# A hybrid decoder layer: ten x tiles turned by DMAs instead of TensorE, six of them normed later, first loads in another order

### What does this kernel compute?

```python
h = rmsnorm(x, g_pre_mix)                       # x * rsqrt(mean(x*x) + eps) * g
proj = jnp.einsum('bld,dn->bln', h, w_in)
u_pool, q, k, v, g_ret, g_a, g_r = jnp.split(proj, _split_points(IN_SPLITS), axis=-1)
...
q = rotary(q.reshape(B, L, N_HEADS, DK), pos)
k = rotary(k.reshape(B, L, N_HEADS, DK), pos) * (DK ** -0.5)
...
R = R * g_c[None, :, None, None] + \
    jnp.einsum('bhjd,bhjv->bhdv', kc * zeta[None, :, :, None], vc)
```

### What was edited?

- The ten loop tiles are turned by transposing DMAs on SyncE's queue (`dma_start_transpose`, bf16, straight into hT), not by TensorE. VectorE scales a tile by its root and by g in one instruction, with g spread to all partitions (GX), and ScalarE's scaling pass is gone.
- One x buffer takes the place of three. Tile 7 is normed during the key projections, 8 to 10 during the M blocks, and 11 to 16 inside the first head pair: their loads go through GpSimd's queue, each after the scaling of the tile before it, and the gate weights of the first head pair (whose memory they share) are loaded after them.
- First loads: 32 columns of the small table come first; the rest of it and the rotary table of the context tiles wait for the first context tile; the pooling weights come after the q and k weights. The rotary tables lie in memory by partition.

```diff
-TA_AFTER_K = {4: 0, 6: 1}
-TA_AFTER_M = {1: 2, 3: 3, 5: 4, 7: 5, 9: 6, 11: 7, 13: 8, 14: 9}
+SQUARE_AT = {2: 8, 7: 9, 12: 10}
+SCALE_AT = {3: 8, 8: 9, 13: 10}
+TRANSPOSE_AHEAD_OF = {0: 11, 1: 12, 4: 13, 7: 14, 10: 15, 13: 16}
...
-    cs_in = din("cs", [17, 128, 128])
+    cs_in = din("cs", [128, 17 * 128])
...
-        place(A["G"], B_F, ("x0", 8192), ("x1", 8192), ("x2", 8192))
+        place(A["G"], B_F, ("x0", 8192), ("GX", 8192), ("xa0", 4096), ("xa1", 4096))
...
         # tensor_program
             for t in range(7):
                 k_proj(1, t)
-                if t in TA_AFTER_K:
-                    transpose_x(7 + TA_AFTER_K[t])
...
-                if fc in TA_AFTER_M:
-                    transpose_x(7 + TA_AFTER_M[fc])
...
                     if step == "qk":
-                        w.wait_ge(v_hT, 7 + n)
+                        w.wait_ge(d_xt[n % 2], n)
...
         # scalar_program
-            def norm_b(idx):
-                dst = xa[idx % 2]
-                w.wait_ge(v_nrm, idx)
-                w.wait_own(a_nrm)
-                e.activation(out=dst, in_=xf[idx % 3], func=AF.Copy, scale=stat[:, 2 * idx + 1:2 * idx + 2]).then_inc(
-                    a_nrm.h, a_nrm.up(("h", idx)))
...
             for t in range(7):
-                if t in (0, 2, 4):
-                    norm_a(7 + t // 2)
                 weigh(1, t)
-                if t in (1, 3, 5):
-                    norm_b(7 + t // 2)
-            norm_a(10)
-            norm_b(10)
+                if t == 3:
+                    norm_a(7)
...
-                if fc in TA_AFTER_M and TA_AFTER_M[fc] + 2 < 10:
-                    norm_a(9 + TA_AFTER_M[fc])
-                    norm_b(9 + TA_AFTER_M[fc])
+                if fc in SQUARE_AT:
+                    norm_a(SQUARE_AT[fc])
...
                     if step == "vb":
                         w.wait_ge(p_v, (hp, n))
                         e.copy(out=vS if n == 0 else vb[n % 2], in_=PSf(1)).then_inc(a_v.h, a_v.up((hp, n)))
+                        if hp == 0 and n <= 5:
+                            norm_a(11 + n)
...
         # vector_program
             def root(idx):
                 rs = stat[:, 2 * idx + 1:2 * idx + 2]
                 w.wait_ge(a_nrm, ("sd", idx))
-                e.reciprocal(out=rs, in_=rs).then_inc(v_nrm.h, v_nrm.up(idx))
+                e.reciprocal(out=rs, in_=rs).then_inc(v_nrm.h, v_nrm.up())
+                w.wait_own(v_nrm)
+                w.wait_ge(d_gx, "all")
+                e.scalar_tensor_tensor(out=xa[idx % 2], in0=xf, scalar=rs, in1=GX, op0=ALU.mult,
+                                       op1=ALU.mult).then_inc(v_nrm.h, v_nrm.up(idx))
...
                         e.tensor_tensor(out=qk[n % 2], in0=t1, in1=t2, op=ALU.add).then_inc(
                             v_rot.h, v_rot.up((hp, n)))
+                        if hp == 0 and 1 <= n <= 6:
+                            root(10 + n)
...
+        def load_x_on(e, w):
+            def load_x(idx):
+                if idx >= 8:
+                    w.wait_ge(v_nrm, idx - 1)
+                e.dma_start(out=xf, in_=xsrc(LOOP[idx - 7])).then_inc(
+                    d_x[idx > 10].h, d_x[idx > 10].up(idx, 16))
+            return load_x
...
         # gpsimd_program
-            load_u(0)
             load_qk(0, 0)
             load_qk(0, 1)
+            load_u(0)
...
             w.wait_ge(p_M, (15, 1))
-            w.wait_ge(a_nrm, ("h", 16))
...
+                if hp == 0:
+                    for idx in range(11, 17):
+                        load_x(idx)
+                    w.wait_ge(v_nrm, 16)
+                    w.wait_ge(d_xt[0], 8)
+                    w.wait_ge(d_xt[1], 9)
                 for i in range(6):
                     gates(hp, i)
...
         # sync_program
+            def transpose_x(idx):
+                w.wait_ge(v_nrm, idx)
+                c0 = LOOP[idx - 7] * 128
+                e.dma_start_transpose(out=hT[:, :, c0:c0 + 128], in_=xa[idx % 2]).then_inc(
+                    d_xt[(idx - 7) % 2].h, d_xt[(idx - 7) % 2].up(idx - 7, 16))
+
+            e.dma_start(out=tab[:, 0:32], in_=tab_in[:, 0:32]).then_inc(d_gt.h, d_gt.up("all", 16))
+            w.wait_ge(d_ht[0], "all")
+            e.dma_start(out=tab[:, 32:520], in_=tab_in[:, 32:520]).then_inc(d_tab.h, d_tab.up("all", 16))
+            e.dma_start(out=cs0, in_=cs_in[:, 0:896].rearrange("p (t c) -> p t c", t=7)).then_inc(
+                d_cs0.h, d_cs0.up("all", 16))
+            w.wait_ge(d_wk[1][0], "all")
+            load_x(7)
+            e.dma_start(out=GX, in_=gvec[3].partition_broadcast(128)).then_inc(d_gx.h, d_gx.up("all", 16))
+            e.dma_start(out=cst, in_=cs_in[:, 896:2176].rearrange("p (t c) -> p t c", t=10)).then_inc(
                 d_cs.h, d_cs.up("all", 16))
-            for idx in range(7, 17):
-                load_x(idx)
+            for idx in range(7, 11):
+                if idx > 7:
+                    load_x(idx)
+                transpose_x(idx)
...
                 for s in range(16):
+                    if hp == 0 and s in TRANSPOSE_AHEAD_OF:
+                        transpose_x(TRANSPOSE_AHEAD_OF[s])
                     w.wait_ge(v_st, ("Rs", hp, s))
```

More of the change, by code:

```diff
@@ L188, in build_program @@
     wdn_in = din("wdn", [4, 11, 128, 2048])
-    gvec = din("gvec", [3, D])
+    gvec = din("gvec", [4, D])
     tab_in = din("tab", [128, 520])
@@ L226, in build_program @@
         place(B_MT, B_MISC, ("hT0", 28672), ("tk0", 2048), ("tk1", 2048), ("tk2", 2048))
-        place(A["G"], B_F, ("x0", 8192), ("x1", 8192), ("x2", 8192))
+        place(A["G"], B_F, ("x0", 8192), ("GX", 8192), ("xa0", 4096), ("xa1", 4096))
         place(B_MISC, B_W, ("t1", 2048), ("t2", 2048), ("cs", 5120), ("htok", 28672), ("kp", 14336), ("cs0", 3584),
-              ("xa0", 4096), ("xa1", 4096), ("dt2", 224))
+              ("dt2", 224))
         place(A["htok"], B_W, ("mask0", 2048), ("mask1", 2048), ("u", 5120), ("zT", 4640), ("Rf", 2048), ("Rbf", 1024),
@@ L275, in build_program @@
             "a_gl", "a_dn"))
-        d_tab, d_ident, d_cs0, d_cs, d_band, d_wpool, d_u, d_nr, d_np, d_sc0, d_sc, d_nc, d_misc, d_gb = map(S, (
-            "d_tab", "d_ident", "d_cs0", "d_cs", "d_band", "d_wpool", "d_u", "d_nr", "d_np", "d_sc0", "d_sc", "d_nc", "d_misc",
+        d_gt, d_tab, d_ident, d_cs0, d_cs, d_band, d_wpool, d_u, d_nr, d_np, d_sc0, d_sc, d_nc, d_misc, d_gb = map(S, (
+            "d_gt", "d_tab", "d_ident", "d_cs0", "d_cs", "d_band", "d_wpool", "d_u", "d_nr", "d_np", "d_sc0", "d_sc", "d_nc", "d_misc",
             "d_gb"))
-        d_x = [S("d_x%d" % i) for i in range(3)]
+        d_x = [S("d_x%d" % i) for i in range(2)]
+        d_xt = [S("d_xt%d" % i) for i in range(2)]
+        d_gx = S("d_gx")
         d_ht = [S("d_ht%d" % i) for i in range(7)]
@@ L301, in build_program @@
                   v_rot, v_st, v_gn, v_uo, v_m, v_b, v_h2, v_cv, v_dn, a_nrm, a_kp, a_M, a_v, a_u, a_kpp, a_T, a_st, a_gn,
-                  a_z, a_cast, a_sg, a_b, a_cv, a_gl, a_dn, d_tab, d_ident, d_cs0, d_cs, d_band, d_wpool, d_u, d_nr,
-                  d_np, d_sc0, d_sc, d_nc, d_misc, d_gb] + d_x + d_ht + d_wk[0] + d_wk[1] + d_qk + d_v + d_g + d_mask + d_st + d_sto
+                  a_z, a_cast, a_sg, a_b, a_cv, a_gl, a_dn, d_gt, d_tab, d_ident, d_cs0, d_cs, d_band, d_wpool, d_u, d_nr,
+                  d_np, d_sc0, d_sc, d_nc, d_misc, d_gb] + d_x + d_xt + [d_gx] + d_ht + d_wk[0] + d_wk[1] + d_qk + d_v + d_g + d_mask + d_st + d_sto
                  + d_wo + d_h2 + [d_gf] + d_bx + d_x1 + d_ut + d_up + d_dn + d_fg + d_fx + d_dx + d_y)
@@ L329, in build_program @@
         WO = V("WO", 65536, BF16, "p (k n) -> p k n", k=16)
-        xf = [V("x%d" % i, 8192) for i in range(3)]
+        xf = V("x0", 8192)
+        GX = V("GX", 8192)
         htok = [V("htok", 4096, BF16, boff=4096 * i) for i in range(7)]
@@ L411, in transpose_x @@
                 pb = 4 + 2 * (idx % 2)
[L412 to L416, removed]
+                src = htok[idx]
+                w.wait_ge(d_ht[idx], "all")
                 claim(*range(2 * pb, 2 * pb + 4))
@@ L706, in norm_a @@
                 dst = xa[idx % 2]
-                w.wait_ge(d_x[idx % 3], idx)
+                w.wait_ge(d_x[idx > 10], idx)
                 if idx >= 9:
-                    w.wait_ge(p_tr, idx - 2)
+                    w.wait_ge(d_xt[(idx - 9) % 2], idx - 9)
                 w.wait_own(a_nrm)
-                e.activation(out=dst, in_=xf[idx % 3], func=AF.Square, scale=RD,
+                e.activation(out=dst, in_=xf, func=AF.Square, scale=RD,
                              accum_out=stat[:, 2 * idx:2 * idx + 1]).then_inc(a_nrm.h, a_nrm.up())
@@ L737, in weigh @@
                         a_kp.h, a_kp.up((blk, t)))
-            w.wait_ge(d_tab, "all")
             square(0)
             square(1)
+            w.wait_ge(d_tab, "all")
             for t in range(7):
@@ L941, in root @@
                 w.wait_ge(a_nrm, ("sd", idx))
```

(26 more changed lines are left out.)

### What did one profiled run look like?

The page is one execution under the profiler, slowest core; times in us unless marked ns, Lnnn a source line. Parts: engine busy times, 40 slices in busy tenths (PEclk is TensorE's granted clock), DMA queues, the critical chain, the costliest instruction groups (busy, mean ns, idle before and its releaser), DMA issues.

```text
span 2194.7 us, 33785 instructions; the slowest of 8 cores (2189.3 to 2194.7 us)
## 1 busy us (share of the span) xinstructions
PE 2128.8 (97%) x12672; PEld 1201.9 (55%) x12672; DVE 925.0 (42%) x1689; ACT 815.2 (37%) x1678; POOL 106.4 (5%) x204
## 2 busy tenths in 40 slices
PE   5699999999999999999999999999999999999998
PEld 3356565666665565664445666666666665444443
DVE  4555533453355335432555545454545453000023
ACT  2563531443145215521335555555555553000010
POOL 1000010001000100010000000000000001001000
PEclk9899999999999999999999999999999999999999
DMA  9747382539252834386666333333333335937289
GB/s 157 175 134 152 93 143 32 134 92 150 34 133 74 145 54 126 79 140 129 189 192 128 74 63 73 65 71 66 70 66 69 68 68 103 184 77 132 52 223 303
DMA packets 101516, 247.54 MB, mean 113 GB/s; under 512 B 26334, under 2 KB 64346, under 8 KB 87386
## 3 DMA queue, kind: packets, MB, share of 16 engines
q0 software_dynamic: 28800, 133.95, 36.3%
q1 hardware_dynamic: 69964, 101.99, 15.4%
q10 hardware_dynamic: 2592, 9.44, 1.2%
HBM read 328.68 MB, written 46.35 MB: 171 GB/s over the span
## 4 chain that ended last, share of the span: by engine, by line
PE 90%; DMA 5%; ACT 2%; issue 1%; DVE 1%; POOL 0%; DVEq 0%; ACTq 0%; SPq 0%; POOLq 0%
PE ps L675 31%; PE ps L613 17%; PE ps L691 16%; PE ps L654 6%; PE ps L485 6%; PE ps L476 5%; PE ps L494 3%; DMA arena<-xall 2%; DMA arena<-xs 2%; PE ps L459 1%; PE ps L627 1%; PE ps L504 1%; PE ps L514 1%; PE ps L592 1%; PE ps L598 1%
## 5 line engine op out<-in xcount | busy, mean ns | idle before, releaser
L675 PE MATMUL ps<-arena 128*128 128x384 bf16 (+1 forms) x4224 | 687.9, 326 | 1.2 <-DMA arena<-arena 1.2
L675 PEld LDWEIGHTS ps<-arena 128*128 128x128 bf16 x4224 | 413.2, 98 | 275.8 <-issue 1.6
L613 PE MATMUL ps<-arena 128*128 128x384 bf16 (+1 forms) x2304 | 380.1, 326 | 0.0
L691 PE MATMUL ps<-arena 128*128 128x512 bf16 x1584 | 342.2, 379 | 0.4 <-DVE arena L1238 0.4
L613 PEld LDWEIGHTS ps<-arena 128*128 128x128 bf16 x2304 | 224.5, 98 | 147.1
L691 PEld LDWEIGHTS ps<-arena 128*128 128x128 bf16 x1584 | 155.0, 98 | 187.4 <-issue 0.8
L1193 DVE SCALAR_TENSOR_TENSOR arena<-arena 128x1184 f32<-128x1184 f32 x88 | 127.8, 1452 | 266.4 <-ACT arena L907 258.1
L838 ACT ACTIVATE arena<-ps 128x386 f32<-128x386 f32 x144 | 70.0, 492 | 273.0 <-PE ps L613 234.1
L485 PE MATMUL ps<-arena 128*128 128x512 bf16 x640 | 149.2, 379 | 0.0
L476 PE MATMUL ps<-arena 128*128 128x512 bf16 x640 | 144.6, 379 | 0.0
L654 PE MATMUL ps<-arena 128*128 128x512 bf16 (+1 forms) x640 | 138.6, 379 | 0.8 <-DVE arena L1135 0.8
(11 more groups left out here) (145 smaller groups left out, 1991.9 us busy)
## 6 DMA issues: line engine op xcount, KB each, us to landing
arena<-wup POOLq DMA_DIRECT2D x44, 1024.0 KB, 8.9
arena<-wg POOLq DMA_DIRECT2D x48, 512.0 KB, 12.4
arena<-wdn POOLq DMA_DIRECT2D x44, 512.0 KB, 9.3
arena<-xall SPq DMA_DIRECT2D x17, 1024.0 KB, 7.3
arena<-sr SPq DMA_DIRECT2D x64, 256.0 KB, 3.2
nr_s<-arena SPq DMA_DIRECT2D x64, 256.0 KB, 2.2
x1d<-arena SPq DMA_DIRECT2D x9, 1024.0 KB, 3.8
arena<-x1d SPq DMA_DIRECT2D x9, 1024.0 KB, 13.1
```

The lines of the kernel that those rows point to most:

```text
L613: ins = e.matmul(ps[:, bank * 512:bank * 512 + c1 - c0], lhsT=G[i % 6][:, kc, :], rhs=hT[:, kc, 126 + c0:126 + c1], start=(kc == 0), stop= ...
L675: ins = e.matmul(ps[:, bank * 512:bank * 512 + c1 - c0], lhsT=wb[:, kc, hf * 128:(hf + 1) * 128], rhs=h2T[:, kc, c0:c1], start=(kc == 0), ...
L691: ins = e.matmul(PSf(bank), lhsT=actT[:, kc, 128 * t:128 * t + 128], rhs=DS[down_slot(pc)][:, kc % 4, :], start=(kc == 0), stop=(kc == NJ ...
```

### How fast was the old version?

| what | value |
|---|---|
| median of 3 runs | 2198.5 us (2195.39 to 2302.91) |
| profiled execution, its own time | 2196.29 us |
| its span, slowest core (all cores) | 2194.7 us (2189.3 to 2194.7) |
| TensorE busy | 2128.8 us (97% of the span) |
| VectorE, ScalarE, GpSimd busy | 925.0, 815.2, 106.4 us |
| chain that ended last | PE 90%, DMA 5%, ACT 2% |
| DMA, mean over the span | 113 GB/s |

### What did the forecast say?

TensorE should set the pace of the first 164 us but waits for data. From the profiled 2196 us, -36 (earlier loop) - 1 (first loads) + 15 (work added to the loop) = -22 gave 2174 us, range 2157 to 2190.

### Faster or slower?

The edit cost 0.93% of the run time.

The changed kernel takes 2217.86 us (median of 4 runs) where the kernel before takes 2197.59 us beside it: a ratio of 1.0093, 95% interval 1.0073 to 1.0113, so it is slower by about 0.9%. In some executions of either kernel the cores of one die run at a lower granted clock and take longer; the ratios in this document leave those out. The prediction was 2174 us, range 2157 to 2190.

A forecast was written before the change was run, and what follows sets the result against it.

The forecast's parts named there:

- Both terms of the sum: Loop start 36 us earlier, plus 1 us from first loads; against that, 15 us lost inside the first head pair.
- I estimate 2.5 us of lost TensorE time in each of six steps, 15 us: First head pair: loading, squaring and scaling six tiles with one x buffer costs TensorE 15 us.
- The turning DMAs ... I take them as hidden: Transposing DMAs of the loop tiles, without a row in the profile: claimed to add no time.
- The opposite way: First head pair: turning DMAs hold up state loads behind them, six steps lose 7.5 us each, 45 us, giving 2204 us.
- It does ... 14 key projections, finishing the last at 76.4 us: TensorE before the loop: all 14 key projections done at 76.4 us, the start for counting the loop's start near 127 us.
- And every wait for a normed x tile ahead of the M products: TensorE before M: all these waits removed, including 17.18 us idle, so M's 48.4 us follow 2.5 us after the key projections.
- The reordered first loads give perhaps 1 us more: Start of the kernel: the new order of first loads saves perhaps 1 us beyond the 36 us.

### Why was the prediction wrong?

It forecast 22 us less and the kernel took 20 us more. Both terms of the sum had the right sign and the wrong size, and together they turned it.

**The main cause: the six x loads moved into the first head pair.** The change norms six tiles there with one x buffer. Each tile goes through a ring of scaling (2.36 us), load (6.2 us), square (2.0 us), the rest of ScalarE's step and the rotation. The ring closes every 16.2 us where a step took 11.7 us, and ScalarE, in program order, waits 44.3 us in six waits for x on the slowest core, where it had none. The loop over the tiles of the first head pair lasts 147.2 us in the mean of the cores, after 112.4 us before. With those loads cut to 32 KB, and all else as in the change, it lasts 125.6 us, and the kernel's ratio to the one before falls from 1.0093 to 0.9988; with a quarter of each load the ratio is 1.0019. So the bytes of the loads, with what they slow down beside them, account for 147.2 - 125.6 = 21.6 of the 34.8 us.

**"I estimate 2.5 us of lost TensorE time in each of six steps, 15 us": this step failed in size.** This was the forecast price of the added work. The mechanism was named (one buffer, a load that starts only after the scaling, ScalarE waiting in order), and the load's duration was not far off (forecast 7.3 us, measured 6.2). What was not done was to close the ring: to add scaling, load, square and what follows the square on ScalarE and VectorE, and hold the sum against the step. In the trace the ring exceeds the step by 16.2 - 11.7 = 4.5 us. Nor was the worst step foreseen: the load of the second of the six tiles and the turn of the first were issued half a microsecond apart, took 16 us each, and made that one step 16.5 us longer in the mean of the cores (8.8 us with the turns left out). Part of the loss on the slowest core is the clock: its granted clock was 0.90 over the loop, at half after the waits, and the same work took 120.91 us of busy time after 110.56. Measured, the term was 34.8 us for 15.

**"The turning DMAs ... I take them as hidden": wrong.** This put the turns of the six tiles at nothing. With the six turns of the loop replaced by DMAs of a sixteenth of the data it lasts 138.5 us, so they cost 8.7 us; with the 32 KB loads they cost 3.6 us (125.6 to 122.0). The two savings overlap: both together are 25.2 us, not 21.6 + 8.7, for a turn and a load that run together need both. Alone, a turn lands after about 5 us. Issued within half a microsecond of an x load, it took 16.1 us and the load 15.8. With the squares moved to the end of a step, so that this happened at nearly every tile, the kernel got still slower (ratio 1.0196), and holding each load until the turn had landed brought the turns back to 4.5 us, though the loop still lasted 144.9 us. The Trainium skill, "DMA: Bandwidth & Descriptors", section "Rules for kernel authors", says that spreading DMAs over several issuing engines brings no bandwidth, because all of them run on the same 16 DMA engines. The trace agrees so far: the load came from GpSimd's queue and the turn from SyncE's, and both got slower. But it shows more than that: one after the other they would take 5.3 + 6.2 = 11.5 us, and together they took 16. What adds the rest was not tried.

**The opposite way was named, with another mechanism.** The prediction's way to a slower kernel, 2204 us, was that turns hold up the states behind them in the queue. In the changed kernel the waits for states did not grow (12.2 us in the loop on the slowest core, 8.2 to 12.9 on all, after 16.9 before); it was the x loads. Something like the prediction's way did show in the kernel with the squares moved to the end of a step: there the state stores issued behind a turn and an x load took 11.5 us (median), and ScalarE waited 61.5 us for states on the slowest core. And the states set the limit without the turns, too, as soon as the x wait is taken away: with the squares moved and no turns, ScalarE waits up to 8.6 us for a state whose load was issued right behind an x load, and the loop still lasts 134.4 us. The stretch already moved 121 GB/s before, with the states of the samples on ScalarE's path; in both places tried for the wait, the added megabyte per step cost time.

**"It does ... 14 key projections, finishing the last at 76.4 us": misread.** The line of the trace before that ends at 76.4 us holds 96 matmuls, six projections of 16; with those before it twelve were done. Two more stood behind the wait of 17.18 us. After the change the last ends at 85.4 us on the slowest core, 9 us later than taken: 6.9 us for these two, and 2.0 us because the last eight began later (57.57 us, where the line before began at 55.56).

**"And every wait for a normed x tile ahead of the M products" is removed: not quite.** The square of tile 8 stands in ScalarE's order between two M evictions, its load took 17.8 us beside the value weights and the turn of tile 7, and TensorE waited 6.00 us and then worked at half clock for a while (granted clock 0.50 from 108 to 112 us). No run tried that load apart from the others. So the loop starts at 85.4 + 1.8 (short waits) + 48.4 (M) + 6.0 + about 2.9 (slow clock: 154 M matmuls in 36.09 us, 11 x 3.02 = 33.2 at full clock) = 144.5 us, not 127. In the mean of the cores 18.6 us were won ahead of the loop, for 36 + 1 forecast.

**"The reordered first loads give perhaps 1 us more": they did not.** The first turn began earlier (9.71 for 12.79 us on core 0), but the second half of the first key projection, which waits for its weights, began at 29.84 us for 28.73, and 1.5 us later in the mean of the cores. Which of the reordered loads delayed it was not tried.

In sum: 18.6 us won, 34.8 us lost, 16 us in the mean of the cores and 21.6 us on the slowest, which is the one that counts. Taking the turns and norms from ahead of M did win time; what lost it was the work that was put into the loop instead. Even without the turns and with loads of 32 KB the kernel was only 0.2% faster than before.

Open: the last 9.6 us of the loop (no turns, 32 KB loads) were not divided between the passes and the latency of a small DMA; why a turn and a load together take longer than one after the other is not known; a second x buffer, which would let a load start a step earlier, was not tried.

### What carries over to other kernels?

Before moving a load into a loop with one buffer, write down its ring (what frees the buffer, the load, what uses it, and everything that stands behind that user in each engine's program order) and hold the sum against the loop's step; what exceeds it is lost in each step that the ring sets (about 4.5 us here). See which DMAs one event releases together: one such pair made the dearest step of this loop. Look as well at which transfers already end waits in that stretch: here moving the wait for a megabyte per step to the end of the step did not hide it, because the load then ran beside the states that the loop waits for next. And count the instructions of a line of the timeline before taking its end as the end of a stage.

### What did the runs show that was not expected?

- A transposing DMA of a 128 x 2048 bf16 tile within the core's memory lands in about 5 us alone (the median of ten is 5.3). On the slowest core it took 16.1 us with a 1 MB load beside it, and the load 15.8 us for 6.2.
- The odd cores suffer more. In the changed kernel the loop lasts 141.8 to 144.7 us on cores 0, 2, 4 and 6 and 149.1 to 152.7 us on cores 1, 3, 5 and 7, and the turn that runs beside a load there takes 9.7 to 10.8 us on the former and 15.0 to 17.1 us on the latter; with the squares moved to the end of a step the loops are 147.3 to 148.4 and 171.0 to 177.5 us. In the kernel before the loops of all cores but one (114.0 us) lie between 112.1 and 112.2 us. Why was not tried.
- Issuing a turn occupies SyncE's queue for 1.8 to 3.7 us, where a plain load of a state inside the loop takes it 0.4 us.
